# A tuned two-model kernel on one core: sixteen-row meta operands instead of zero-padded ones

## The chip, the core and the metric

The kernel runs on one core of a Trainium2 chip, as one program. The time is device microseconds of one execution, and the kernel before has three: 1527.17, 1524.31 and 1526.87 us, with a median of 1526.87 us. One more thing comes from an execution: the profile, a record of every instruction of it. The profiled execution is one that took 1527.17 us.

## The reference

The reference computes a first model of two layers (a convolution and gating mixer, then a dense or a mixture-of-experts feed-forward part) and feeds its 256 tokens to a second model of one layer. Only the second matters here. It puts 16 meta tokens ahead of the 256, and has two attentions over them:

```
meta = broadcast(meta_tokens); pad = zeros(112 rows)
h = concatenate([pad, meta, x])          # 112 + 16 + 256 rows
sb_q, sb_k, sb_v, sw_q, sw_k, sw_v, sb_z, sw_z, g_sb, g_sw = split(rms_norm(h) @ w_in)

# stick breaking, 8 heads of 64
z = q k^T * scale;  mask = (s < t) & valid(s)
log_1m = where(mask, log_sigmoid(z) - z, 0)
suffix = sum of log_1m over the keys behind s
w = where(mask, exp(log_sigmoid(z) + suffix), 0);  o_sb = w @ v

# sliding window of 128 with a sink, 16 query heads of 64 on 2 key heads
probs = softmax([masked q k^T * scale, sink])[..., :-1];  o_sw = probs @ v

merged = sigmoid(g_sb) * ((o_sb * silu(sb_z)) @ w_sb) + sigmoid(g_sw) * ((o_sw * silu(sw_z)) @ w_sw)
out = rms_norm(h + merged @ w_out)[:, 128:]
```

The 16 meta tokens are keys and values in both attentions: for every query in stick breaking, and for the first block of 128 queries in the sliding window. The 112 pad rows are never valid.

## The kernel before, in words

**Engines and order.** TensorE (PE), VectorE (DVE), ScalarE (ACT), GpSimd (POOL) and SyncE (SP) each run a list of instructions in the order in which the program writes them, and wait on semaphores. There is no scheduler: the order of the second model is what `second_tensor`, `second_vector` and `second_scalar` write. Weights come in chunks of 128 x 2048 numbers, `rawb`, which the SP queue loads three deep. ScalarE copies a chunk to `highb` in a shorter format (line 620), VectorE makes `lowb` as the difference (line 814), and TensorE multiplies by both parts in three products (`three`, lines 465 to 467). These three-product groups are the bulk of TensorE's work, and the attention's smaller products stand between them: a chunk's projection, then a piece of attention, then the next chunk.

**Rows of a product.** A matrix product on TensorE has a stationary operand (first argument after the output; a weight load, PEld in the profile, puts it into the array) and a moving one that streams past it. Both have as many partitions (rows) as there are terms in the sum. The profile writes the part of the array that a product takes as rows x columns: `128*128` is 128 terms and 128 outputs, `128*16` is 128 terms and 16 outputs, `64*128` is one head's 64 terms, `16*128` is 16 terms. A product of plain f32 operands is two records of the trace on each of PE and PEld; one on the shorter format is one record.

**The meta tokens.** Their values are 16 rows. `meta_v` holds the values of both attentions, and `sb_xm` holds the stick-breaking terms of meta keys against the 256 queries of two heads. Both tiles have 128 partitions, of which partitions 0 to 15 are written by the work (lines 653 to 663, 731, 853, 940). Partitions 16 to 127 are set to zero once, by two memsets on VectorE (lines 937 and 938, with a `step`, a wait of the engine for its own earlier instruction), so that products over all 128 rows give the right sums.

**Who reads them.** There are three places, all on TensorE:

- `sb_suffix(p)`, for each of four pairs of heads and each head r: three products with 128 outputs (lines 1155 to 1157), then three with 16 outputs into the meta rows (1159 with `sb_xm` moving, 1160 and 1161 with `sb_x` moving).
- `sb_output(p)`, for each pair and head: five products with 64 columns: line 1172 on `sb_x`, line 1173 on `sb_xm` and `meta_v`, lines 1174 and 1175 on `sb_x`, line 1176 on `sb_xm` and `meta_v`.
- `sw_output(h)`, for h = 0 to 3 (the first block of queries) and each of four heads: line 1255 with `meta_v` moving against 128 transposed probability rows in `pt`, then line 1258 on the real keys. For h = 4 to 7 line 1257 stands in place of 1255.

`pt` is filled by transposes of all 128 probability columns; those of columns 16 to 127 are zero for the meta block, since the mask put them at -1e30.

Of the kernel before, what the change touches and what calls it, by code (L numbers as in the profile page):

```python
# [14 lines left out]
F32 = mybir.dt.float32  # L15
# [3 lines left out]
ALU = mybir.AluOpType  # L19
ACT = mybir.ActivationFunctionType  # L20
AX = mybir.AxisListType

P = 128
T = 256
# [31 lines left out]
META = 16  # L56
HD = 64
SBH, SWH, KVH = 8, 16, 2
SBW = SBH * HD
SWW = SWH * HD  # L60
KVW = KVH * HD
# [54 lines left out]
def model_program(nc, a, out):  # L116
# [7 lines left out]
    def place(name, shape, dt, cursor=None):  # L124
        cur = at if cursor is None else cursor
        t = nc.alloc_sbuf_tensor_at(name, list(shape), dt, offset=cur[0])
        cur[0] += nbytes(shape, dt)
        return t
# [10 lines left out]
    spare = curb  # L139
# [23 lines left out]
    cur = [R0 + 16384]  # L163
    sig = place("sig", [P, CT, T], F32, [cur[0]])
    u = place("u", [P, NB, CC], F32, cur)
# [30 lines left out]
    cur = [R0]  # L196
# [5 lines left out]
    cur = [R0]  # L202
# [10 lines left out]
    cur = [R0 + 33792]  # L213
# [11 lines left out]
    cur = [nc.sbuf_usable_end // 32 * 32 - 2112]  # L225
# [8 lines left out]
    cur = [R0 + 22528]  # L234
# [22 lines left out]
    z_sw = place("z_sw", [P, NB, SWW], F32, spare)  # L257
    gsig = place("gsig", [P, 2, NB, D], F32, spare)
    qkv = place("qkv", [P, NB, SWW + 2 * KVW], F32, spare)
    meta_v = place("meta_v", [P, SBW + 2 * KVW], F32, spare)  # L260
    swkk = place("swkk", [P, NB, 2 * KVW], F32, spare)
    swkm = place("swkm", [META, 2 * KVW], F32, spare)
    rtmp = place("rtmp", [P, 8 * HD], F32, spare)
    assert spare[0] <= ring_end, (spare, ring_end)
    cur = [R0]
    sbqT = place("sbqT", [P, SBH // 2, T], F32, cur)
    sbkT = place("sbkT", [P, SBH // 2, TM], F32, cur)
    sb_x = place("sb_x", [P, 2, 2, 3 * P], F32, cur)
    sb_xm = place("sb_xm", [P, 2, 2 * T], F32, cur)
    sbv = place("sbv", [P, NB, SBW], F32, cur)  # L270
    swqT = place("swqT", [P, SWH // 2, T], F32, cur)
    swkT = place("swkT", [P, KVH, TM], F32, cur)
# [3 lines left out]
    pt = place("pt", [P, 4, 4 * P], F32, cur)  # L276
# [6 lines left out]
    one = place("one", [P, 1], F32, cur)  # L283
# [5 lines left out]
    cur = [R0]  # L289
# [8 lines left out]
    ps = nc.alloc_psum_tensor("ps", [P, 8, 512], F32)  # L298
# [215 lines left out]
    mv_filled, mv_read, half_filled, tile_read = sem("mv_filled"), sem("mv_read"), sem("half_filled"), sem("tile_read")  # L514
    col_filled, kt_made, qt_made = sem("col_filled"), sem("kt_made"), sem("qt_made")
    rope_q, rope_made, qk_filled, qk_act, qk_dve = sem("rope_q"), sem("rope_made"), sem("qk_filled"), sem("qk_act"), sem("qk_dve")
# [10 lines left out]
    upto, minus_ones = csec[:, 0:P], csec[:, P:2 * P]  # L527
# [77 lines left out]
    def second_scalar(act, n_items, prepare, norm_std, xt_high, finish):  # L605
        steps = [0]

        def step(ins):

            steps[0] += 1  # L610
            ins.then_inc(act_steps, 1)
            act.wait_ge(act_steps, steps[0])
# [35 lines left out]
        def sb_log(p):  # L648

            s, meta, u = SB_BANK[p % 2], SB_META[p % 2], p % 2  # L650
            act.wait_ge(sbz_filled, p + 1)
            nc.scalar.activation(sb_x[:, u, :, :], ps[:, s:s + 2, 0:3 * P], ACT.Abs)
            step(nc.scalar.activation(sb_xm[0:META, u, :], ps[0:META, meta, :], ACT.Abs))
            nc.scalar.activation(sb_x[:, u, :, :], sb_x[:, u, :, :], ACT.Exp, scale=-1.0)
            step(nc.scalar.activation(sb_xm[0:META, u, :], sb_xm[0:META, u, :], ACT.Exp, scale=-1.0))
            nc.scalar.activation(sb_x[:, u, :, :], sb_x[:, u, :, :], ACT.Ln, bias=one[:, 0:1]).then_inc(sb_log_made, 1)
            nc.scalar.activation(sb_xm[0:META, u, :], sb_xm[0:META, u, :], ACT.Ln, bias=one[0:META, 0:1]).then_inc(sb_log_made, 1)

        def sb_weights(p):
            s, meta, u = SB_BANK[p % 2], SB_META[p % 2], p % 2  # L660
            act.wait_ge(sbs_filled, p + 1)
            nc.scalar.activation(sb_x[:, u, :, :], ps[:, s:s + 2, 0:3 * P], ACT.Exp).then_inc(sb_w_made, 1)
            nc.scalar.activation(sb_xm[0:META, u, :], ps[0:META, meta, :], ACT.Exp).then_inc(sb_w_made, 1)

        def query_fill(n):
            act.wait_ge(qk_filled, n + 2)
# [61 lines left out]
        query_tile(3)  # L728
        sb_log(0)
        read(KV, 0)  # L730
        nc.scalar.activation(meta_v[0:META, SBW:], ps[0:META, FILL[0], 2 * KVW:4 * KVW], ACT.Copy).then_inc(mv_read, 1)
        read(KV, 1)
        high2(9)
        sb_log(1)
# [73 lines left out]
    def second_vector(dve, n_items, step, norm_sum, norm_apply, xt_low, add_last_item):  # L808
# [8 lines left out]
        def rotate(rows, src, heads, n):  # L817
            half = HD // 2
            v3 = src.rearrange("p (h d) -> p h d", h=heads)
            tmp = rtmp[0:rows, 0:heads * HD].rearrange("p (h d) -> p h d", h=heads)  # L820
            c, sn = (angle(n, k)[0:rows, :].rearrange("p (o d) -> p o d", o=1) for k in (0, 1))
            nc.vector.tensor_tensor(tmp[:, :, 0:half], v3[:, :, half:HD], sn[:, :, 0:half].to_broadcast([rows, heads, half]), ALU.mult)
            step(nc.vector.tensor_tensor(tmp[:, :, half:HD], v3[:, :, 0:half], sn[:, :, half:HD].to_broadcast([rows, heads, half]), ALU.mult))
            step(nc.vector.tensor_tensor(v3, v3, c.to_broadcast([rows, heads, HD]), ALU.mult))
            return nc.vector.tensor_tensor(v3, v3, tmp, ALU.add)

        def twice(target, src):
            return nc.vector.tensor_copy(target.rearrange("p (g u d) -> p g u d", g=KVH, u=2),
                                         src.rearrange("p (g o d) -> p g o d", g=KVH, o=1)
                                         .to_broadcast([target.shape[0], KVH, 2, HD]))  # L830

        def rope_keys():
            dve.wait_ge(second_landed, 48)
            dve.wait_ge(mv_read, 2)
            step(rotate(META, meta_v[0:META, SBW:SBW + KVW], KVH, 2))
            twice(swkm[:, :], meta_v[0:META, SBW:SBW + KVW]).then_inc(rope_made, 1)
            dve.wait_ge(tile_read, 4)
            for b in range(NB):
                step(rotate(P, qkv[:, b, SWW:SWW + KVW], KVH, b))
                twice(swkk[:, b, :], qkv[:, b, SWW:SWW + KVW]).then_inc(rope_made, 1)  # L840
# [7 lines left out]
        def sb_m(p):  # L848

            s, meta, u = SB_BANK[p % 2], SB_META[p % 2], p % 2  # L850
            dve.wait_ge(sb_log_made, 2 * p + 2)
            nc.vector.scalar_tensor_tensor(sb_x[:, u, :, :], ps[:, s:s + 2, 0:3 * P], 0.0, sb_x[:, u, :, :], ALU.max, ALU.add).then_inc(sb_m_made, 1)
            nc.vector.scalar_tensor_tensor(sb_xm[0:META, u, :], ps[0:META, meta, :], 0.0, sb_xm[0:META, u, :], ALU.max, ALU.add).then_inc(sb_m_made, 1)

        def sb_read(p):
            dve.wait_ge(sbo_filled, p + 1)
# [77 lines left out]
        xt_low(4, 0, V_BANKS)  # L934
        xt_low(4, 1, V_BANKS)
        low2(2)
        nc.vector.memset(sb_xm[:, :, :], 0.0)
        step(nc.vector.memset(meta_v[:, :], 0.0))
        dve.wait_ge(mv_filled, 1)
        nc.vector.tensor_copy(meta_v[0:META, 0:SBW], ps[0:META, 3, :]).then_inc(mv_read, 1)  # L940
        for c in range(3, 9):
            low2(c)
        sb_m(0)
# [98 lines left out]
    def second_tensor(pe, n_items, norm_transposes, last_item):  # L1042
# [106 lines left out]
        def sb_suffix(p):  # L1149

            s, meta, u = SB_BANK[p % 2], SB_META[p % 2], p % 2
            pe.wait_ge(sb_m_made, 2 * p + 2)
            for r in range(2):
                m0, m1 = sb_x[:, u, r, 0:T], sb_x[:, u, r, T:3 * P]
                nc.tensor.matmul(ps[:, s + r, 0:T], upto, m0, start=False, stop=False, **mmx)
                nc.tensor.matmul(ps[:, s + r, T:3 * P], upto, m1, start=False, stop=False, **mmx)
                nc.tensor.matmul(ps[:, s + r, P:T], minus_ones, m1, start=False, stop=True, **mmx)
                c = r * T
                nc.tensor.matmul(ps[0:META, meta, c:c + T], upto[:, 0:META], sb_xm[:, u, c:c + T], start=False, stop=False, **mmx)
                nc.tensor.matmul(ps[0:META, meta, c:c + T], minus_ones[:, 0:META], m0, start=False, stop=False, **mmx)  # L1160
                mm = nc.tensor.matmul(ps[0:META, meta, c + P:c + T], minus_ones[:, 0:META], m1, start=False, stop=True, **mmx)
            mm.then_inc(sbs_filled, 1)
# [78 lines left out]
        def sw_output(h):  # L1241
            b, g, half = half_step(h)
            pe.wait_ge(pt_act, h + 1)
            pe.wait_ge(pt_dve, h + 1)
            if h:
                pe.wait_ge(swo_made, h)
            else:
                pe.wait_ge(sb_w_made, 8)
            vc, mc = SWW + KVW + HD * g, SBW + KVW + HD * g
            for n in range(4):  # L1250
                slot, c = 2 * (h % 2) + n // 2, 2 * (n % 2) * P
                first = (h % 2) * 4 * HD + n * HD
                o = ps[:, PV_BANK, first:first + HD]
                if b == 0:
                    nc.tensor.matmul(o, pt[:, slot, c:c + P], meta_v[:, mc:mc + HD], start=True, stop=False)
                else:
                    nc.tensor.matmul(o, pt[:, slot, c:c + P], qkv[:, 0, vc:vc + HD], start=True, stop=False)
                mm = nc.tensor.matmul(o, pt[:, slot, c + P:c + 2 * P], qkv[:, b, vc:vc + HD], start=False, stop=True)
            mm.then_inc(pv_done, 1)
# [1376 lines left out]
```

## Time and profile before

| | |
|---|---|
| median of three runs | 1526.87 us (1524.31 to 1527.17) |
| profiled execution, own time | 1527.17 us |
| its span, first to last instruction | 1525.3 us |
| PE busy | 1478.5 us, 97% |
| DVE busy | 1118.5 us, 73% |
| ACT busy | 904.0 us, 59% |
| mean granted TensorE clock | 0.992 of full speed |

The span is 1.87 us shorter than the profiled execution's own time. The second model's attention lies between about 1240 and 1460 us of the span. A row of the timeline is: start in us from the span's start, length in us, engine, line, operation, output and inputs, shape, how many records were merged in the row, and in brackets how long the engine was idle before it and what ended that. "issue" is idle time for which the profile shows no one waited for. In a row of a weight load the releaser "issue" says that the load could have been given out earlier as far as semaphores go.

### The profile page before, as it was taken

How to read it: one execution, taken by the hardware profiler on the slowest of the kernel's cores; microseconds unless marked ns; L12 is line 12 of the kernel's file. 1: busy time of each engine (PE TensorE's matmuls, PEld its weight loads, DVE VectorE, ACT ScalarE, POOL GpSimd, SP SyncE). 2: the span in 40 equal slices, each digit the busy share in tenths (PEclk: the TensorE clock that was granted, in tenths of full speed). 3: DMA queues.
4: the chain of work that ended last, by engine and by line, in shares of the span. 5: the costliest groups of instructions: out<-in, count | busy, mean ns of one | idle time of the engine just before them, and what ended most of it. 6: DMA issues, size and time to landing. Idle time of an engine off the chain costs nothing.

```text
span 1525.3 us, 19266 instructions
## 1 busy us (share of the span) xinstructions
PE 1478.5 (97%) x7580; PEld 1251.6 (82%) x7580; DVE 1118.5 (73%) x977; ACT 904.0 (59%) x770; POOL 130.6 (9%) x118
## 2 busy tenths in 40 slices
PE   6999999999999999999999999999999999999998
PEld 6869999897777888888888888888878688778786
DVE  6986545379778888788887888978879964535555
ACT  5554343245656677776777767677667645444543
POOL 3600000054010000000000000000036110000000
PEclk9999999999998999999999999999999999999999
DMA  9358974353459999999999999999999744233241
GB/s 332 138 172 278 328 247 179 113 197 108 154 216 342 362 377 376 371 386 354 384 374 364 390 351 375 388 356 391 356 394 383 266 145 135 84 110 111 83 166 56
DMA packets 118810, 407.67 MB, mean 267 GB/s; under 512 B 5824, under 2 KB 31600, under 8 KB 118752
## 3 DMA queue, kind: packets, MB, share of 16 engines
q1 hardware_dynamic: 114576, 392.84, 70.5%
q0 software_dynamic: 3104, 10.22, 1.9%
q10 hardware_dynamic: 1072, 3.80, 0.6%
q8 instruction: 40, 0.66, 0.2%
q14 instruction: 18, 0.15, 0.0%
HBM read 400.02 MB, written 18.87 MB: 275 GB/s over the span
## 4 chain that ended last, share of the span: by engine, by line
PE 81%; DVE 11%; issue 3%; ACT 3%; DMA 2%; ACTq 0%; DVEq 0%; SPq 0%
PE ps L465 22%; PE ps L466 22%; PE ps L467 22%; DVE low L449 3%; DVE yT L1911 3%; DVE low L455 1%; PE ps L2588 1%; PE ps L2261 1%; ACT high L444 1%; DMA raw<-in_moe_wg 1%; PE ps L2223 1%; DMA raw<-in_moe_wu 1%; DVE xn L1848 1%; DMA raw<-in_moe_wd 1%; PE ps L1237 1%
## 5 line engine op out<-in xcount | busy, mean ns | idle before, releaser
L455 DVE TENSOR_TENSOR low<-raw,high 128x2816 fp32r<-128x2816 f32 (+1 forms) x168 | 522.5, 3126 | 100.1 <-ACT high L444 100.0
L444 ACT ACTIVATE high<-raw 128x2816 fp32r<-128x2816 f32 (+1 forms) x168 | 428.6, 2561 | 108.8 <-PE ps L467 56.8
L465 PE MATMUL ps<-high,xTm_hi 128*128 128x384 f32 (+2 forms) x1144 | 424.1, 371 | 13.5 <-DVE low L449 7.2
L466 PE MATMUL ps<-low,xTm_hi 128*128 128x384 f32 (+2 forms) x1144 | 419.4, 367 | 0.0
L467 PE MATMUL ps<-high,xTm_lo 128*128 128x384 f32 (+2 forms) x1144 | 419.2, 366 | 0.0
L449 DVE TENSOR_TENSOR low<-raw,high 128x2816 fp32r<-128x2816 f32 (+2 forms) x72 | 202.9, 2826 | 77.0 <-ACT high L438 76.9
L465 PEld LDWEIGHTS ps<-high,xTm_hi 128*128 128x128 f32 x1144 | 215.7, 189 | 48.4 <-DVE low L449 7.9
L467 PEld LDWEIGHTS ps<-high,xTm_lo 128*128 128x128 f32 x1144 | 215.8, 189 | 28.1
L466 PEld LDWEIGHTS ps<-low,xTm_hi 128*128 128x128 f32 x1144 | 215.7, 189 | 27.8
L438 ACT ACTIVATE high<-raw 128x2816 fp32r<-128x2816 f32 (+2 forms) x72 | 168.3, 2343 | 117.8 <-PE ps L467 101.8
L465 PE MATMUL ps<-high,eT_hi 128*128 128x512 f32 x352 | 142.8, 406 | 0.9 <-DVE low L455 0.8
L466 PE MATMUL ps<-low,eT_hi 128*128 128x512 f32 x352 | 139.2, 395 | 0.0
L467 PE MATMUL ps<-high,eT_lo 128*128 128x512 f32 x352 | 138.8, 394 | 0.0
L814 DVE TENSOR_TENSOR lowb<-rawb,highb 128x2048 fp32r<-128x2048 f32 x35 | 79.9, 2287 | 38.1 <-ACT highb L620 38.1
L620 ACT ACTIVATE highb<-rawb 128x2048 fp32r<-128x2048 f32 x35 | 66.8, 1911 | 59.9 <-PE ps L467 44.8
L467 PEld LDWEIGHTS ps<-high,eT_lo 128*128 128x128 f32 x352 | 66.1, 188 | 16.1
L465 PEld LDWEIGHTS ps<-high,eT_hi 128*128 128x128 f32 x352 | 66.2, 188 | 15.7 <-DVE low L455 1.9
L466 PEld LDWEIGHTS ps<-low,eT_hi 128*128 128x128 f32 x352 | 66.3, 188 | 13.6
L465 PE MATMUL ps<-highb,xTm_hi 128*128 128x512 f32 (+3 forms) x184 | 71.2, 387 | 0.0
L466 PE MATMUL ps<-lowb,xTm_hi 128*128 128x512 f32 (+3 forms) x184 | 70.1, 381 | 0.0
L467 PE MATMUL ps<-highb,xTm_lo 128*128 128x512 f32 (+3 forms) x184 | 69.6, 378 | 0.0
L1519 POOL TENSOR_SCALAR diag<-small,cols 128x128 f32<-128x128 f32 x62 | 63.3, 1039 | 23.8 <-DVE cols L1957 23.8
(408 smaller groups left out, 1796.8 us busy)
## 6 DMA issues: line engine op xcount, KB each, us to landing
raw<-in_moe_wg SPq DMA_DIRECT2D x64, 1408.0 KB, 8.3
raw<-in_moe_wu SPq DMA_DIRECT2D x64, 1408.0 KB, 9.3
raw<-in_moe_wd SPq DMA_DIRECT2D x48, 1536.0 KB, 8.5
rawb<-in_w_in SPq DMA_DIRECT2D x25, 1024.0 KB, 5.1
raw<-in_w_in SPq DMA_DIRECT2D x16, 1024.0 KB, 6.7
raw<-in_moe_wd SPq DMA_DIRECT2D x16, 1024.0 KB, 7.9
raw<-in_ffn_wg SPq DMA_DIRECT2D x8, 1408.0 KB, 7.7
raw<-in_ffn_wu SPq DMA_DIRECT2D x8, 1408.0 KB, 7.6
```

Of the source, the lines that this page charges most:

```text
L438: nc.scalar.activation(high[:, c % SPLITS, 0:n], raw[:, c % RAWS, 0:n], ACT.Copy).then_inc(hi_made, 1)
L444: nc.scalar.activation(high[:, j % SPLITS, 0:n], raw[:, j % RAWS, 0:n], ACT.Copy).then_inc(hi_made, 1)
L449: nc.vector.tensor_tensor(low[:, c % SPLITS, 0:n], raw[:, c % RAWS, 0:n], f(high[:, c % SPLITS, 0:n]), ALU.subtract).then_inc(lo_made, 1)
L455: nc.vector.tensor_tensor(low[:, j % SPLITS, 0:n], raw[:, j % RAWS, 0:n], f(high[:, j % SPLITS, 0:n]), ALU.subtract).then_inc(lo_made, 1)
L465: nc.tensor.matmul(out, xh, wh, start=first, stop=False)
L466: nc.tensor.matmul(out, xh, wl, start=False, stop=False)
L467: return nc.tensor.matmul(out, xl, wh, start=False, stop=last)
L620: nc.scalar.activation(highb[:, c % SPLITS, :], rawb[:, c % RAWSB, :], ACT.Copy).then_inc(bhi_made, 1)
L814: nc.vector.tensor_tensor(lowb[:, c % SPLITS, :], rawb[:, c % RAWSB, :], f(highb[:, c % SPLITS, :]), ALU.subtract).then_inc(blo_made, 1)
L1237: mm = nc.tensor.transpose(ps[:, PT_BANK, (2 * n + kb) * P:(2 * n + kb + 1) * P], prob[:, h % 2, 2 * second + n, kb * P:kb * P + P], ident)
L1519: ins = pool.tensor_scalar(diag[:, k, :], ident, w, None, ALU.mult)
L1911: ins = nc.vector.scalar_tensor_tensor(yT[:, t, :], src, w, yT[:, t, :], ALU.mult, ALU.add)
```

## The change

`sb_xm` and `meta_v` become tiles of 16 partitions. Every instruction that wrote partitions 0 to 15 writes the same elements, with the slice spelled in another way. The two memsets and the `step` behind them go, so the copy of line 940 no longer waits for VectorE's own counter. The readers now take 16 rows: the moving or stationary operand is the 16-row tile, and the partner is cut to its first 16 rows (`upto[0:META, 0:META]`, `pt[0:META, ...]`). In `sb_output` both operands come from the two tiles, so no line is changed there, but the products have 16 terms all the same. The tiles take as many bytes of each partition as before, so no other tile moves.

```
-    meta_v = place("meta_v", [P, SBW + 2 * KVW], F32, spare)
+    meta_v = place("meta_v", [META, SBW + 2 * KVW], F32, spare)
...
-    sb_xm = place("sb_xm", [P, 2, 2 * T], F32, cur)
+    sb_xm = place("sb_xm", [META, 2, 2 * T], F32, cur)
...
-            step(nc.scalar.activation(sb_xm[0:META, u, :], ps[0:META, meta, :], ACT.Abs))
+            step(nc.scalar.activation(sb_xm[:, u, :], ps[0:META, meta, :], ACT.Abs))
...
-        nc.vector.memset(sb_xm[:, :, :], 0.0)
-        step(nc.vector.memset(meta_v[:, :], 0.0))
         dve.wait_ge(mv_filled, 1)
-        nc.vector.tensor_copy(meta_v[0:META, 0:SBW], ps[0:META, 3, :]).then_inc(mv_read, 1)
+        nc.vector.tensor_copy(meta_v[:, 0:SBW], ps[0:META, 3, :]).then_inc(mv_read, 1)
...
-                nc.tensor.matmul(ps[0:META, meta, c:c + T], upto[:, 0:META], sb_xm[:, u, c:c + T], start=False, stop=False, **mmx)
+                nc.tensor.matmul(ps[0:META, meta, c:c + T], upto[0:META, 0:META], sb_xm[:, u, c:c + T], start=False, stop=False, **mmx)
                 nc.tensor.matmul(ps[0:META, meta, c:c + T], minus_ones[:, 0:META], m0, start=False, stop=False, **mmx)
...
-                    nc.tensor.matmul(o, pt[:, slot, c:c + P], meta_v[:, mc:mc + HD], start=True, stop=False)
+                    nc.tensor.matmul(o, pt[0:META, slot, c:c + P], meta_v[:, mc:mc + HD], start=True, stop=False)
```

Only VectorE's list of instructions changes in kind or order. Around the memsets, ahead of the second model's projections, it was this (`lowb` is the low part of a weight chunk, `xTm_lo` that of the transposed tokens, `mv_filled` says that TensorE has made the meta values):

```order
L1855 TENSOR_TENSOR xTm_lo<-ps,xTm_hi 128x4x128 [waits xt_hi] x4
L814 TENSOR_TENSOR lowb<-rawb,highb 128x2048 [waits bhi_made]
L937 MEMSET sb_xm 128x1024
L938 MEMSET meta_v 128x768
L940 COPY meta_v<-ps 16x512 [waits mv_filled,dve_steps]
L814 TENSOR_TENSOR lowb<-rawb,highb 128x2048 [waits bhi_made] x6
```

The two memsets went, and the copy moved up to where the first of them stood. In the changed kernel, whose lines behind the memsets have numbers smaller by two:

```order
L1853 TENSOR_TENSOR xTm_lo<-ps,xTm_hi 128x4x128 [waits xt_hi] x4
L814 TENSOR_TENSOR lowb<-rawb,highb 128x2048 [waits bhi_made]
L938 COPY meta_v<-ps 16x512 [waits mv_filled]
L814 TENSOR_TENSOR lowb<-rawb,highb 128x2048 [waits bhi_made] x6
```

Nothing else moved on VectorE. TensorE keeps its list, instruction for instruction. Within `sb_output(p)` it is the following five products twice, once for each head of the pair, before and after the change:

```order
L1172 MATMUL ps<-sbv,sb_x 128x64 [waits sb_w_made]
L1173 MATMUL ps<-meta_v,sb_xm 128x64
L1174 MATMUL ps<-sbv,sb_x 128x64
L1175 MATMUL ps<-sbv,sb_x 128x64
L1176 MATMUL ps<-meta_v,sb_xm 128x64
```

The position of these five stays; what differs is that the second and the fifth have 16 terms instead of 128.

## Rows read from the trace of the kernel before

**Rows 1.** The page: busy time of the engines, and the chain by engine.
```profile
PE 1478.5 (97%) x7580; PEld 1251.6 (82%) x7580; DVE 1118.5 (73%) x977; ACT 904.0 (59%) x770; POOL 130.6 (9%) x118
...
PE 81%; DVE 11%; issue 3%; ACT 3%; DMA 2%; ACTq 0%; DVEq 0%; SPq 0%
```

**Rows 2.** Stretches: PE, PEld, DVE, ACT, POOL busy (instructions), granted clock, DMA share, GB/s.
```profile
1284.00:1353.00 69.00, 68.90 (x371) 52.59 (x370) 28.46 (x34) 30.74 (x35) 0.00 (x0) 1.00 0.32 105
...
1378.00:1413.00 35.00, 35.00 (x208) 28.10 (x207) 16.87 (x32) 17.62 (x41) 0.00 (x0) 1.00 0.38 121
```

**Rows 3.** The longest of PE's two waits for another engine, 1230 to 1470 us.
```profile
PE ps L1237 <- ACT pt L685: 1.4, 2, 0.7
```

**Rows 4.** Timeline of DVE around the memsets, 1229 to 1242 us.
```profile
1232.79 0.91 DVE L937 MEMSET sb_xm<- 128x1024 f32 x1 [0.16 <-issue]
1233.81 0.70 DVE L938 MEMSET meta_v<- 128x768 f32 x1
1234.54 0.68 DVE L940 COPY meta_v<-ps 16x512 f32<-16x512 f32 x1
1239.30 2.29 DVE L814 TENSOR_TENSOR lowb<-rawb,highb 128x2048 fp32r<-128x2048 f32 x1 [4.08 <-ACT highb L620]
```

**Rows 5.** Timeline of weight loads at the first product behind the wait for mv_read.
```profile
1239.41 0.19 PEld L467 LDWEIGHTS ps<-highb,xTm_lo 128*128 128x128 f32 x1
1239.64 0.19 PEld L1114 LDWEIGHTS ps<-xTm_hi,highb 128*128 128x128 f32 x1
```

**Rows 6.** Timeline of matmuls in one sb_suffix, head 0 and start of head 1.
```profile
1284.71 0.39 PE L1157 MATMUL ps<-sb_x,csec 128*128 128x128 f32 x2
1285.03 0.60 PE L1159 MATMUL ps<-sb_xm,csec 128*16 128x256 f32 x2
...
1285.90 0.38 PE L1161 MATMUL ps<-sb_x,csec 128*16 128x128 f32 x2
1286.21 0.70 PE L1155 MATMUL ps<-sb_x,csec 128*128 128x256 f32 x2
1286.75 0.39 PE L1156 MATMUL ps<-sb_x,csec 128*128 128x128 f32 x2
```

**Rows 7.** Timeline of weight loads in sb_output(0), second and last product, sixteen records apart.
```profile
1294.25 0.30 PEld L1173 LDWEIGHTS ps<-meta_v,sb_xm 128*128 128x128 f32 x2
...
1296.04 0.30 PEld L1176 LDWEIGHTS ps<-meta_v,sb_xm 128*128 128x128 f32 x2
```

**Rows 8.** Timeline of matmuls at the 16-row transposes, 34.8 to 37.5 us.
```profile
35.19 0.28 PE L2248 MATMUL ps<-xTm_lo,high 128*128 128x256 f32 x1
35.31 0.28 PE L2249 MATMUL ps<-xTm_hi,low 128*128 128x256 f32 x1
35.52 0.66 PE L2305 MATMUL ps<-small,xm 16*128 16x16 f32 x8
```

**Rows 9.** Timeline of weight loads, 128-row and 64-row products of sw_scores(0).
```profile
1359.61 0.29 PEld L1221 LDWEIGHTS ps<-swkT,swqT 64*128 64x128 f32 x2 [0.23 <-issue]
1359.83 0.30 PEld L1222 LDWEIGHTS ps<-swkT,swqT 64*128 64x128 f32 x2
1360.25 0.10 PEld L1217 LDWEIGHTS ps<-swm,identb 128*128 128x128 bf16 x1
```

**Rows 10.** Timeline of matmuls behind a 16-output product: a projection's first two.
```profile
1288.47 0.50 PE L465 MATMUL ps<-highb,xTm_hi 128*128 128x512 f32 x1
1288.81 0.40 PE L466 MATMUL ps<-lowb,xTm_hi 128*128 128x512 f32 x1
```

**Rows 11.** Weight loads of transposes by form: busy us, mean ns, idle before.
```profile
L2305 PEld LDWEIGHTS ps<-small,xm 16*128 16x128 f32 x8 | 0.6, 136 | 0.1
L1186 PEld LDWEIGHTS ps<-small,swkk 128*128 128x128 f32 x4 | 0.4, 140 | 0.0
```

**Rows 12.** Matmul records of two changed lines by form, 1240 to 1480 us.
```profile
L1255 PE MATMUL ps<-meta_v,pt 128*128 128x64 f32 x32 | 6.0, 268 | 0.0
...
L1173 PE MATMUL ps<-meta_v,sb_xm 128*128 128x64 f32 x16 | 3.1, 275 | 0.0
```

More of the change, by code:

```diff
@@ L652, in sb_log @@
             nc.scalar.activation(sb_x[:, u, :, :], ps[:, s:s + 2, 0:3 * P], ACT.Abs)
-            step(nc.scalar.activation(sb_xm[0:META, u, :], ps[0:META, meta, :], ACT.Abs))
+            step(nc.scalar.activation(sb_xm[:, u, :], ps[0:META, meta, :], ACT.Abs))
             nc.scalar.activation(sb_x[:, u, :, :], sb_x[:, u, :, :], ACT.Exp, scale=-1.0)
-            step(nc.scalar.activation(sb_xm[0:META, u, :], sb_xm[0:META, u, :], ACT.Exp, scale=-1.0))
+            step(nc.scalar.activation(sb_xm[:, u, :], sb_xm[:, u, :], ACT.Exp, scale=-1.0))
             nc.scalar.activation(sb_x[:, u, :, :], sb_x[:, u, :, :], ACT.Ln, bias=one[:, 0:1]).then_inc(sb_log_made, 1)
-            nc.scalar.activation(sb_xm[0:META, u, :], sb_xm[0:META, u, :], ACT.Ln, bias=one[0:META, 0:1]).then_inc(sb_log_made, 1)
+            nc.scalar.activation(sb_xm[:, u, :], sb_xm[:, u, :], ACT.Ln, bias=one[0:META, 0:1]).then_inc(sb_log_made, 1)
         def sb_weights(p):
@@ L662, in sb_weights @@
             nc.scalar.activation(sb_x[:, u, :, :], ps[:, s:s + 2, 0:3 * P], ACT.Exp).then_inc(sb_w_made, 1)
-            nc.scalar.activation(sb_xm[0:META, u, :], ps[0:META, meta, :], ACT.Exp).then_inc(sb_w_made, 1)
+            nc.scalar.activation(sb_xm[:, u, :], ps[0:META, meta, :], ACT.Exp).then_inc(sb_w_made, 1)
         def query_fill(n):
@@ L730, in second_scalar @@
         read(KV, 0)
-        nc.scalar.activation(meta_v[0:META, SBW:], ps[0:META, FILL[0], 2 * KVW:4 * KVW], ACT.Copy).then_inc(mv_read, 1)
+        nc.scalar.activation(meta_v[:, SBW:], ps[0:META, FILL[0], 2 * KVW:4 * KVW], ACT.Copy).then_inc(mv_read, 1)
         read(KV, 1)
@@ L834, in rope_keys @@
             dve.wait_ge(mv_read, 2)
-            step(rotate(META, meta_v[0:META, SBW:SBW + KVW], KVH, 2))
-            twice(swkm[:, :], meta_v[0:META, SBW:SBW + KVW]).then_inc(rope_made, 1)
+            step(rotate(META, meta_v[:, SBW:SBW + KVW], KVH, 2))
+            twice(swkm[:, :], meta_v[:, SBW:SBW + KVW]).then_inc(rope_made, 1)
             dve.wait_ge(tile_read, 4)
@@ L852, in sb_m @@
             nc.vector.scalar_tensor_tensor(sb_x[:, u, :, :], ps[:, s:s + 2, 0:3 * P], 0.0, sb_x[:, u, :, :], ALU.max, ALU.add).then_inc(sb_m_made, 1)
-            nc.vector.scalar_tensor_tensor(sb_xm[0:META, u, :], ps[0:META, meta, :], 0.0, sb_xm[0:META, u, :], ALU.max, ALU.add).then_inc(sb_m_made, 1)
+            nc.vector.scalar_tensor_tensor(sb_xm[:, u, :], ps[0:META, meta, :], 0.0, sb_xm[:, u, :], ALU.max, ALU.add).then_inc(sb_m_made, 1)
         def sb_read(p):
```

## The prediction

> **What bounds the kernel now.** The page comes first: TensorE is busy for 97% of the span and holds 81% of the chain that ended last [rows 1]. The question for this change is whether that also holds where the meta operands are used. The stretches show it: from 1284 to 1353 us, with the stick-breaking products, PE is busy for 68.90 of 69.00 us, and from 1378 to 1413 us, with the first block of the sliding window, for 35.00 of 35.00 us [rows 2]. VectorE and ScalarE are busy for about half of either. The list of waits agrees: between 1230 and 1470 us PE's longest wait is 1.4 us in two pieces, behind a copy of ScalarE [rows 3]; the only other one is 0.3 us. The clock is 1.00 in both stretches. So a microsecond added to TensorE's sequence there is a microsecond of the kernel, and one taken from VectorE there is worth nothing unless it ends a wait of PE.
>
> **The removed memsets: 0 us.** They take 0.91 and 0.70 us, and with the gap between them the copy of line 940 starts 1.75 us later than the first memset [rows 4]. The copy would end at about 1233.5 instead of 1235.2 us. Two things hide this. TensorE's first product behind its wait for the copy loads weights at 1239.64 us, 0.23 us behind the load before it, the ordinary distance, so it was not waiting; it has some 4.4 us in hand [rows 5]. VectorE's next instruction, the low part of a weight chunk at 1239.30 us, was idle for 4.08 us before it, because of ScalarE's high part [rows 4], which itself waits for TensorE to free a slot. Both sides of the bound are 0 and -1.75 us, the latter if the copy did end a wait; I take 0. The smaller writes cost what they did, since they always covered 16 partitions.
>
> **What 16 rows do to one product.** The stream of columns is as long as before: 64 columns in `sb_output` and `sw_output`, 256 in `sb_suffix`. The weight load is of 128 columns as before, too. A 16-row transpose loads its weights in 136 ns and a 128-row one in 140 ns [rows 11], so fewer rows save nothing there.
>
> The Trainium skill says the same of weight loads ("TensorE: Matmul & The Clock Gate", section LDWEIGHTS): their time goes by the columns, not by the number of rows. By it the saving would be nil, and the trace agrees, with 136 against 140 ns.
>
> **What it does to the sequence.** This is the term that decides. In the trace a change of the form of the product leaves a gap on TensorE. Three forms stand in `sb_suffix` [rows 6]. Line 1157 is two records of 128 columns, 0.11 us each, started at 1284.71, so its stream is over at 1284.93; the 128*16 product that follows starts at 1285.03, a gap of 0.10 us. Its two products of 256 columns take 0.87 us, 0.43 each. Line 1161 starts at 1285.90 and streams until 1286.12; the next 128*128 product starts its load at 1286.21, a gap of 0.09 us. And its successor starts 0.54 us later, where 0.43 is the stream of such a product: the first load, 0.11 us, lay hidden under the preceding stream elsewhere, and here it could not. Behind such a change a projection's second record stands 0.34 us behind the first, where 0.23 is usual: 0.11 us again [rows 5, 10].
>
> Is a change in the number of rows of the same kind? Two places say yes. Ahead of the 16-row transposes a 128-row record starts at 35.31 us, and such a record takes 0.12 us; they start at 35.52, a gap of 0.09 [rows 8]. And between 64 rows and 128: four records load from 1359.61 us at 0.11 each, until 1360.05; the last of them streams 128 columns, 0.11 us, until 1360.16; the next load is at 1360.25, a gap of 0.09 [rows 9].
>
> In the Trainium skill this is a rule ("TensorEngine Tiling (Array Packing)", Key Properties): changing the tiling mode drains the TensorE. It speaks against this change. By it each alternation between 16 and 128 rows pays; without it the sum below would be 0. The trace agrees, with 0.09 us at each of the places just read.
>
> Now the price of one switch. In `sb_output` the loads set the pace: sixteen records from 1294.25 to 1296.04 us, 0.112 us each [rows 7], more than the 0.054 us in which 64 columns stream (256 columns take 0.215 per record [rows 6]). With a switch, the next load waits until the last 64 columns have streamed, 0.054, and for the gap, 0.09: **0.145 us** a switch. Where the product ahead of it is a projection, whose long stream hid the load, it is the gap and the load, 0.09 + 0.11 = 0.20 us.
>
> **The count.**
> - `sb_output`: the row counts of the five products are 128, 16, 128, 128, 16, and what follows has 128. That is 4 switches a head, 8 a pair, 32 in all (line 1173 has 16 records, which is 8 products, and line 1176 another 8 [rows 12]). 32 x 0.145 = 4.6 us.
> - `sw_output`, h = 0 to 3: 16, 128, 16, 128 and so on, behind a projection. That is one entry of 0.20 and 7 switches of 0.145, 1.2 us; times 4 = 4.9 us (line 1255 has 32 records, 16 products [rows 12]).
> - `sb_suffix`: line 1159 goes from 128*16 to 16*16. The switch ahead of it was there already; the one behind it, to line 1160, is new. Its load is of 16 columns only, so 0.10 us, as at the entry of [rows 6]: 8 x 0.10 = 0.8 us.
>
> The sum is 4.6 + 4.9 + 0.8 = 10.3 us. PE has no idle time there to absorb it, and the other engines, with half their time free, follow. Made against the profiled execution, which took 1527.17 us with a span of 1525.3, it gives 1537.5. That execution was the slowest of three, 0.3 us over their median; from the median the forecast is **1537.2 us**.
>
> Bounds of the term: the least is the gap alone at each of the 72 switches, 72 x 0.09 = 6.5 us; the most is gap and load at 64 of them and 0.11 at eight, 13.7 us. I take the middle value, because the row in which the load-bound pace is seen to restart [rows 9] fits it to 0.01 us.
>
> **Rivals.**
> 1. *No switch.* The array's form depends only on outputs, and a short sum is padded by the hardware, so nothing changes: 1526.9 us. For it: most gaps read above involve a change to 16 outputs. Against it: rows 8 and 9 have 128 outputs throughout.
> 2. *Faster.* The short load pays. The eight 16-row transposes are loading for 0.6 us together at 0.136 each [rows 11], so they follow each other by (0.6 - 0.14)/7 = 0.066 us, where `sb_output` has 0.112. If the 64 new 16-row load records (32 in each attention) had that pace, without a gap, it would be 64 x 0.046 = 2.9 us less, 1524.0; with the memsets' 1.75 us behind it, more. It decides once a switch costs under 0.04 us. Against it: loads of transposes are shorter whatever the rows [rows 11].
> 3. *Partly absorbed.* The sliding window's 4.9 us meet a wait that is not TensorE's: the scores, the maximum and the exponentials run on the other engines between the pieces, and only the stick-breaking part counts: 5.4 us, 1532.3. Against it: rows 2 and 3, where PE waits for nobody before 1413 us.
> 4. *Dearer.* Every switch costs gap and whole load: 13.7 us, 1540.6. For it: the rows with a long stream show 0.20 [rows 6, 10].
>
> **How the numbers follow.** Chances: the forecast 0.71, rival 1 0.09, rival 2 0.03, rival 3 0.09, rival 4 0.08. The forecast's own width is about 2.5 us either way, 1534.7 to 1539.7. The range takes in rivals 3 and 4 and leaves out the first two, 0.12: 1531.5 to 1541.0. Three executions of one kernel lie 2.9 us apart, 0.2%, which is about what can be told from no change. Slower by more than that is the forecast with rivals 3 and 4, 0.88; within it rival 1 with part of rival 2, 0.09; faster 0.03.
>
> **What would show it.** In the changed profile, lines 1173, 1176 and 1255 carry the form 16*128 and line 1159 is 16*16. The weight loads behind them stand idle for about 0.1 us with "issue" as their releaser. In `sb_output(0)` the loads of the second product and of the last start 1.79 us apart now [rows 7]; six switches lie between them, so it becomes 2.66. Each of `sw_output(0)` to `sw_output(3)` takes 1.2 us more, and `sw_output(4)` to `(7)`, whose products all have 128 rows, take what they took. PE's waits for others stay at 1.7 us, the copy of meta_v starts right behind the low part, and VectorE's idle time behind it grows by 1.75 us. I am wrong if the form changes and the distance between products doesn't, or if the added time in the stretches is there but the span is not longer.

## The result, and the profile after

The changed kernel takes 1552.6 us (median of four, 1546.03 to 1552.84) against 1526.17 us of the kernel before beside it: a ratio of 1.0167 with a 95% interval of 1.0137 to 1.0198. It is slower, as forecast, but by 26 us where 10.3 were forecast, and outside the range.

The first view is the table of stretches, as in [rows 2] (PE, PEld, DVE, ACT and POOL busy with instruction counts, granted clock, DMA share, GB/s), of the changed kernel:

```profile
1240.00:1284.00 44.00, 44.00 (x315) 38.44 (x313) 20.10 (x25) 23.62 (x30) 2.24 (x2) 1.00 0.50 165
1284.00:1353.00 69.00, 69.00 (x312) 49.35 (x311) 27.20 (x31) 26.84 (x33) 0.00 (x0) 0.90 0.25 79
1353.00:1378.00 25.00, 24.65 (x128) 19.23 (x126) 7.99 (x11) 8.73 (x16) 0.00 (x0) 1.00 0.31 102
1378.00:1413.00 35.00, 35.00 (x163) 26.14 (x164) 14.57 (x26) 13.45 (x35) 0.00 (x0) 0.78 0.28 89
1413.00:1447.00 34.00, 34.00 (x153) 25.61 (x152) 12.80 (x25) 13.71 (x36) 0.00 (x0) 0.88 0.24 80
```

PE is as full as before, but it gets less done: 312 instructions in 69 us where there were 371, and 163 in 35 us where there were 208 [rows 2]. The column behind the busy times tells why. The granted clock, which was 1.00 in both stretches of the kernel before, is 0.90 and 0.78. The engine ran at the lower of its two levels, 1.2 instead of 2.4 GHz, for part of them. The other two stretches of the kernel before, which [rows 2] leaves out, were at 1.00 too:

```profile
1353.00:1378.00 25.00, 24.76 (x136) 19.21 (x137) 13.33 (x22) 12.06 (x32) 0.00 (x0) 1.00 0.26 85
1413.00:1447.00 34.00, 32.63 (x185) 26.42 (x185) 17.77 (x26) 18.48 (x35) 0.00 (x0) 1.00 0.27 93
```

Closer up, on PE alone (PE busy and records, granted clock, DMA share, GB/s):

```profile
1284.00:1292.00 8.00, 8.00 (x38) 1.00 0.46 146
1292.00:1296.00 4.00, 4.00 (x23) 0.90 0.00 0
1296.00:1304.00 8.00, 8.00 (x28) 0.62 0.35 109
1304.00:1308.00 4.00, 4.00 (x21) 1.00 0.13 48
1388.00:1392.00 4.00, 4.00 (x22) 0.84 0.78 262
1392.00:1400.00 8.00, 8.00 (x30) 0.50 0.40 131
1400.00:1404.00 4.00, 4.00 (x17) 0.88 0.00 0
```

`sb_output(0)` lies in 1292 to 1295.5 us and `sw_output(0)` in 1388 to 1390.7. The clock is full until each of them, and falls at its end. What stands behind it pays. This is the timeline of matmuls in a projection after `sw_output(0)`:

```profile
1397.67 0.63 PE L467 MATMUL ps<-highb,xTm_lo 128*128 128x512 f32 x1
1398.10 0.63 PE L465 MATMUL ps<-highb,xTm_hi 128*128 128x512 f32 x1
1398.52 0.63 PE L466 MATMUL ps<-lowb,xTm_hi 128*128 128x512 f32 x1
```

Each 512-column record now takes 0.43 us from start to start, where [rows 5] has 0.23. A projection has no part in the change: the loss doesn't show in the changed products themselves.

The switches themselves came out as forecast. Weight loads of the changed `sb_output(0)`, whose forms are 16*128 now:

```profile
1292.39 0.29 PEld L1171 LDWEIGHTS ps<-meta_v,sb_xm 16*128 16x128 f32 x2
1292.75 0.30 PEld L1172 LDWEIGHTS ps<-sbv,sb_x 128*128 128x128 f32 x2
1292.97 0.30 PEld L1173 LDWEIGHTS ps<-sbv,sb_x 128*128 128x128 f32 x2
1293.34 0.29 PEld L1174 LDWEIGHTS ps<-meta_v,sb_xm 16*128 16x128 f32 x2
1293.70 0.30 PEld L1170 LDWEIGHTS ps<-sbv,sb_x 128*128 128x128 f32 x2
...
1295.01 0.37 PEld L1174 LDWEIGHTS ps<-meta_v,sb_xm 16*128 16x128 f32 x2
```

Two records and a switch take 0.36 us (1292.39 to 1292.75), four and a switch 0.59 (1292.75 to 1293.34). The model gave 0.365 and 0.59. From the second product's load to the last one's it is 2.62 us, where 1.79 stood before [rows 7] and 2.66 was forecast.

Nor did the memsets matter. Timeline of VectorE behind the same low part as in [rows 4]:

```profile
1230.35 0.67 DVE L938 COPY meta_v<-ps 16x512 f32<-16x512 f32 x1
1237.09 2.29 DVE L814 TENSOR_TENSOR lowb<-rawb,highb 128x2048 fp32r<-128x2048 f32 x1 [6.07 <-ACT highb L620]
```

The copy starts without the 1.75 us, and the idle time behind it grew from 4.08 to 6.07 us. PE's waits between 1230 and 1490 us are 1.4 and 0.3 us, as in [rows 3].

For the comparisons below one number per profile is handy: the time from the weight load of line 1114 (1112 in the changed kernel), the first product behind the wait for `mv_read`, to the end of the span. It leaves out the first 1240 us, whose length differs by a few us from one execution to the next without any change. For the kernel before it is 1525.3 - 1239.64 = 285.7 us; for the changed one 1550.2 - 1237.44 = 312.8. The attention and what follows it take 27.1 us more, of which 10.3 are accounted for by switches. The rest, 16.8 us, goes with the clock: if all work in the three slow stretches followed it, the loss would be an estimated 0.10 x 69 + 0.22 x 35 + 0.12 x 34 = 18.7 us, and part of the work (the gaps, for one) need not follow it. Each kernel has one profile, so differences of a microsecond or two in this number carry little; the timed executions are set beside it in the table below.

### The profile page after: what moved, and what is told of

Same layout as the page of the kernel before. It is cut to its first block, busy times and chain, and to the rows that moved or that the text cites. A ratio compares the mean times of both kernels' runs of the same rounds, so it can differ in the third digit from the quotient of the medians.

```text
span 1550.2 us, 19263 instructions
## 1 busy us (share of the span) xinstructions
PE 1504.0 (97%) x7580; PEld 1263.5 (82%) x7580; DVE 1116.3 (72%) x975; ACT 904.5 (58%) x770; POOL 134.9 (9%) x118
## 4 chain that ended last, share of the span: by engine, by line
PE 83%; DVE 11%; issue 2%; ACT 2%; DMA 2%; ACTq 0%; DVEq 0%; SPq 0%
PE ps L465 22%; PE ps L466 22%; PE ps L467 22%; DVE low L449 3%; DVE yT L1909 3%; PE ps L2586 1%; DVE low L455 1%; PE ps L2259 1%; DMA raw<-in_moe_wg 1%; ACT high L444 1%; PE ps L1235 1%; DMA raw<-in_moe_wu 1%; PE ps L1256 1%; DVE xn L1846 1%; PE ps L1222 1%
## 5 line engine op out<-in xcount | busy, mean ns | idle before, releaser
L465 PE MATMUL ps<-highb,xTm_hi 128*128 128x512 f32 (+3 forms) x184 | 74.8, 407 | 0.0
L466 PE MATMUL ps<-lowb,xTm_hi 128*128 128x512 f32 (+3 forms) x184 | 73.3, 398 | 0.0
```

What stands on the lines that cost most here:

```text
L465: nc.tensor.matmul(out, xh, wh, start=first, stop=False)
L466: nc.tensor.matmul(out, xh, wl, start=False, stop=False)
```

## The experiments

The questions: do the parts add up; is the clock lost by the gaps at the switches or by the short products; and can the price of a switch be won back in the kernel before? Code is shortened; the products and operands are those of the kernels. Ratios are to the kernel before, run beside each one on the same chip.

**Parts alone.** Each kernel is the one before, tiles padded and memsets in place, with 16 rows at one of the three readers:

```
-                vm = meta_v[:, c:c + HD]                    # sb_output; sb_xm likewise
+                vm = meta_v[0:META, c:c + HD]
...
-   nc.tensor.matmul(o, pt[:, slot, c:c + P], meta_v[:, mc:mc + HD], ...)          # sw_output
+   nc.tensor.matmul(o, pt[0:META, slot, c:c + P], meta_v[0:META, mc:mc + HD], ...)
...
-   ... upto[:, 0:META], sb_xm[:, u, c:c + T] ...                                  # sb_suffix
+   ... upto[0:META, 0:META], sb_xm[0:META, u, c:c + T] ...
```

> Only the stick-breaking outputs take 16 rows; sliding window and suffix keep their zero-padded 128 rows, and both memsets stay. Switch theory: 32 switches of 0.145 us, 4.6 us. Clock theory: the changed kernel also lost TensorE clock (granted 0.90 in 1284 to 1353 us, 0.78 and 0.88 behind it, against 1.00 before), so this one gives 4.6 us plus about 5 us of clock, and its granted clock falls below 1.00 only behind sb_output. If the loss comes only from the sliding window's part, it is 4.6 us and a clock of 1.00.

> Only the sliding window's outputs for h = 0 to 3 take 16 rows; the rest is as before. Switch theory alone: 4.9 us. With the clock: 4.9 plus about 9 us, some 14 us, and a granted clock near 0.8 in the 50 us behind the first sw_output. The sum of this and the stick-breaking run should be the whole 26 us if the parts don't help one another.

> Only line 1159 in sb_suffix takes 16 rows (16*16 instead of 128*16), memsets kept. Switch theory: 8 x 0.10 = 0.8 us. The changed kernel's excess of 26 us is 8.4 (stick-breaking outputs alone) and 14.7 (sliding window alone); 3 us are left for this part, so with its effect on the clock up to +3 us.

Measured: the stick-breaking outputs alone 1533.92 us, ratio 1.0050 (1.0033 to 1.0067); the sliding window alone 1540.22 us, 1.0089 (1.0069 to 1.0108); the suffix alone 1526.96 us, 1.0002 (0.9993 to 1.0012). In the number per profile they are 291.8, 301.2 and 286.4 us, so +6.1, +15.5 and +0.7; in the medians of the timed executions +8.4, +14.7 and +0.4. The suffix's +0.7 fits its 0.8 us of switches, with a clock of 1.00, but by time it isn't told apart from no change. The stick-breaking part costs 4.6 and some clock (0.98 in 1284 to 1380 us): 1.5 us in its profile, 3.8 by the medians, where I had put about 5. The sliding window costs three times its 4.9. Together they make 22.3 of 27.1 us by the profiles and 23.5 of 26.4 by the medians. In the profiles the clock from 1284 to 1380 us is 0.93 with all three and 0.98 or more with each alone, so it looks as if the parts lower it more in company, but by time the difference is within the intervals.

**The readers alone.** All three readers with 16 rows, but the 128-partition tiles and the two memsets kept.

> The changed kernel with the two memsets (and 128-partition tiles) left in; the readers take 16 rows. Theory: memsets are hidden, so this equals the changed kernel, about +26 us against before, within its own spread. If the memsets were worth their 1.75 us, +28.

Measured: 1551.11 us, ratio 1.0160 (1.0145 to 1.0176), and 312.7 us in the number per profile, against 312.8. The memsets are worth nothing that shows, and the loss is all in the readers. The clock repeats too: 0.90, 1.00, 0.78 and 0.88 in the four stretches, as in the changed kernel.

**Sixty-four rows.** The same, with `[0:64]` at all three readers.

> All three places take 64 of the zero-padded rows instead of 16: as many switches of the array's form, four times the rows. If the gaps at the switches cost the clock, the time is that of the changed kernel, +26 us against before. If the empty rows of the array (less work per product) cost it, the loss of clock shrinks and the time lies nearer to +10 us.

Measured: 1547.79 us, ratio 1.0131 (1.0111 to 1.0151), 309.7 us, +24.0. Four times the rows bring back 3 us, and all of it late. In the first two slow stretches the clock (last column but two) is the changed kernel's 0.90 and 0.78, and only the third has 0.97 where that had 0.88:

```profile
1284.00:1353.00 69.00, 69.00 (x312) 0.90 0.24 79
1378.00:1413.00 35.00, 35.00 (x164) 0.78 0.27 90
1413.00:1447.00 34.00, 34.00 (x170) 0.97 0.23 80
```

So the loss isn't in proportion to the rows left out. This leans to the gaps, but doesn't settle it, since 64 rows are still half of 128.

**As many switches, no short product.** The kernel before, with a tiny product ahead of each start of an accumulation, in `sb_output` and for b = 0 in `sw_output`:

```
+                nc.tensor.matmul(o0[0:META, 0:META], ident[0:META, 0:META], ident[0:META, 0:META], start=True, stop=True, **mmx)
                 nc.tensor.matmul(o0, sb_x[:, u, r, 0:P], v0, start=True, stop=False)
```

> All real products keep 128 rows, as before; ahead of each group that starts an accumulation in sb_output and in sw_output (h = 0 to 3) stands one extra product of 16 rows by 16 outputs by 16 columns, whose result is overwritten. So there are as many switches as in the changed kernel (32 and 32), and no real product is short. Switch theory without clock: about +9.5 us. If gaps cost the clock: about +25 us, with granted clock below 0.9 in the same stretches. If short rows of the real products cost it: +9.5 us and clock 1.00.

Measured: 1534.64 us, ratio 1.0052 (1.0035 to 1.0069), 296.8 us, +11.1. By the medians it is +9.2, about the 9.5 of the switches alone; the profiled execution, at 1537.21 us, was the slowest of its four. Weight loads of its `sw_output(0)`:

```profile
1384.00 0.11 PEld L1257 LDWEIGHTS ps<-small 16*16 16x16 f32 x2 [0.36 <-issue]
1384.14 0.30 PEld L1258 LDWEIGHTS ps<-meta_v,pt 128*128 128x128 f32 x2
1384.36 0.30 PEld L1261 LDWEIGHTS ps<-qkv,pt 128*128 128x128 f32 x2
1384.73 0.10 PEld L1257 LDWEIGHTS ps<-small 16*16 16x16 f32 x2
1384.87 0.30 PEld L1258 LDWEIGHTS ps<-meta_v,pt 128*128 128x128 f32 x2
```

One head takes 1384.00 to 1384.73, 0.73 us. The changed kernel has this for the same head:

```profile
1387.97 0.29 PEld L1253 LDWEIGHTS ps<-meta_v,pt 16*128 16x128 f32 x2 [0.36 <-issue]
1388.33 0.30 PEld L1256 LDWEIGHTS ps<-qkv,pt 128*128 128x128 f32 x2
1388.70 0.29 PEld L1253 LDWEIGHTS ps<-meta_v,pt 16*128 16x128 f32 x2
```

Again 0.73 us (1387.97 to 1388.70): two switches, as much gap, the same pace. What differs is the rows at work between the gaps: both products have 128 here, and the tiny one stands beside them. And the granted clock of the tiny kernel, PE alone, where the changed one has 0.84, 0.50 and 0.88:

```profile
1384.00:1388.00 4.00, 4.00 (x33) 1.00 0.81 262
1388.00:1396.00 8.00, 8.00 (x46) 1.00 0.41 133
1396.00:1400.00 4.00, 4.00 (x30) 1.00 0.00 0
1292.00:1300.00 8.00, 8.00 (x46) 0.80 0.00 1
```

In the sliding window it is 1.00 throughout. So gaps of this size and number don't take the clock there by themselves. Behind `sb_output(0)`, the last row, it is 0.80 once. That one dip can't be put down to the gaps for certain: the same profile has another from 1140 to 1150 us, where nothing was added and the kernel before has 1.00.

```profile
1140.00:1150.00 10.00, 8.19 (x32) 0.83 1.02 415
```

Nor do the four timed executions show a loss: their clock over the whole span is 0.993 on average, as for the kernel before beside them.

The Trainium skill, in "TensorE: Matmul & The Clock Gate" (section A second HAM failure mode: psum-queue depth-cycling), tells of a kernel in which frequent micro-idles of the engine between groups of products made the clock swing. In the sliding window here two gaps a head left it at 1.00, so for these gaps the measurement decides; whether the single 0.80 in 1292 to 1300 us is of that kind, no run here shows.

**Short products, few switches.** The changed kernel with its 16-row products put together: in `sb_output(p)` the four of 16 rows first and then the six of 128, and likewise in `sw_output`.

```
-            for n in range(4):        # 16 rows, 128 rows, 16 rows, 128 rows, ...
+            for n in range(4):        # all four of 16 rows
+                nc.tensor.matmul(o(n), pt[0:META, ...], meta_v[:, mc:mc + HD], start=n == 0, stop=False, **mmx)
+            for n in range(4):        # then all four of 128 rows
+                nc.tensor.matmul(o(n), pt[:, ...], qkv[:, b, vc:vc + HD], start=False, stop=True, **mmx)
```

> The changed kernel with its 16-row products put together: in sb_output(p) the four 16-row products first, then the six of 128 rows; in sw_output(h), h = 0 to 3, the four 16-row ones first. Switches fall from 64 to 16 there. By the gaps alone: 16 x 0.145 to 0.20 plus the suffix's 0.8 is 3.1 to 4.0 us over before. If rows cost the clock by themselves, its granted clock still falls below 1.00 behind the outputs and it is slower than that; if it takes gaps and short rows together, the clock comes back.

> The changed kernel with its 16-row products put together, as in the grouped 16-row run, but with one start of the accumulation per bank, so that the sums are the reference's. Same products and shapes, so the same time: +3 to +4 us against before and a granted clock of 1.00 behind the outputs. A clock below 0.95 there would say that the earlier run was an exception.

The first of the two has `start=True` at each of the four 16-row products. All its products have the right shapes, but part of the meta sum is lost: its output has a relative error of 0.25, since the second start in a bank of PSUM (the memory in which products are summed) drops what an unfinished neighbour had. The other differs from it only in the starts, and has the reference's sums. Measured: 1530.13 us, ratio 1.0021 (1.0011 to 1.0032), and 1530.52 us, ratio 1.0040 (1.0024 to 1.0055); 289.1 and 289.2 us, so +3.4 and +3.5 where 3.1 to 4.0 were worked out (by the medians +3.5 and +4.5). And the clock of the second:

```profile
1284.00:1380.00 96.00, 95.65 (x507) 1.00 0.30 98
1380.00:1480.00 100.00, 98.62 (x536) 1.00 0.32 106
```

It is 1.00. The same 16-row products that cost 27 us when they alternate cost 3.5 when they don't. So short products don't take the clock by themselves either. In this kernel it took both: gaps, and few rows at work between them. That need not be two conditions. Gaps and missing rows both lower the work that the array does per microsecond, and the runs can't tell a loss that follows that one quantity from one that needs each of the two.

**Fewer switches in the kernel before.** Its own small products change form too. Here they are sorted by form, with 128 padded rows kept: in `sb_scores` both heads' 64-row products, then the masks, then the 16-output ones; in `sb_suffix` and `sw_scores` the same idea.

```
             for r in range(2):
                 nc.tensor.matmul(ps[:, s + r, 0:T], sbkT[rows, p, 0:P], ...)           # 64*128
                 nc.tensor.matmul(ps[:, s + r, T:3 * P], sbkT[rows, p, P:T], ...)
+            for r in range(2):
                 nc.tensor.matmul(ps[:, s + r, 0:P], identb[:, :], sbm[:, :], ...)      # 128*128
                 nc.tensor.matmul(ps[:, s + r, T:3 * P], identb[:, :], sbm[:, :], ...)
+            for r in range(2):
                 mm = nc.tensor.matmul(ps[0:META, meta, r * T:r * T + T], ...)          # 128*16
```

> The kernel before, with its own changes of form put together: in sb_scores both heads' 64-row products, then the 128-row mask products, then the two 16-output ones; in sb_suffix the two heads' 128-output products, then their six 16-output ones; in sw_scores both mask products ahead of the 64-row ones. Same products, same operands, 128 zero-padded rows kept. By the switch price of 0.145 to 0.20 us: sb_scores saves 3 of 6 switches in four pairs, sb_suffix 2 of 4, sw_scores 2 of 4 in eight steps, together 12 + 8 + 16 = 36 switches, 5 to 7 us faster than before. If the gap is not a price of the switch but of these small products as such, no change.

> The kernel before with only sb_scores grouped. The grouped kernel gained 10.8 us where 36 switches at 0.145 to 0.20 us give 5 to 7. Theory: the two heads' 64-row products, now back to back, run side by side in the two halves of the array, as the trace of the grouped kernel shows (four records in the time of two). Then sb_scores saves 12 switches, 1.7 to 2.4 us, and 4 x 0.6 us of overlap, 4.1 to 4.8 us in all. Without overlap: 1.7 to 2.4.

> The grouped kernel (36 switches fewer than before) with one more step: for the last two pairs, whose sb_scores stands right behind a sb_suffix that ends on 16-output products, the 16-output products come first, then the 64-row ones, then the masks. That saves 2 of 4 switches twice, 4 x 0.15 to 0.20: 0.6 to 0.8 us faster than the grouped one, so 11 to 12 us faster than the kernel before. If switches between forms other than by rows are free here, it equals the grouped one, -10.8 us.

Measured: all three places sorted, 1515.81 us against 1526.61, ratio 0.9930 (0.9917 to 0.9944), 275.0 us, -10.7. `sb_scores` alone: 1522.54 us, 0.9976 (0.9966 to 0.9986), 281.5 us, -4.2 (by the medians -3.4). With the last step: 1514.95 us, 0.9932 (0.9918 to 0.9946), 274.5 us; its 0.5 us over the sorted kernel is in the profile, but within the intervals it is not told apart. All are faster than both kernels of this case.

The gain was larger than the switches, and the timeline of matmuls of the first `sb_scores` in the sorted kernel shows what else there was:

```profile
1262.77 0.71 PE L1141 MATMUL ps<-sbqT,sbkT 64*128 64x256 f32 x4
1263.31 0.40 PE L1142 MATMUL ps<-sbqT,sbkT 64*128 64x128 f32 x4
1263.63 0.23 PE L1144 MATMUL ps<-sbm,identb 128*128 128x128 bf16 x1
```

Line 1141 now is four records, of both heads, in the 0.54 us from 1262.77 to 1263.31. In the kernel before one head's two records take the same time. These are its rows at the same place:

```profile
1263.38 0.70 PE L1141 MATMUL ps<-sbqT,sbkT 64*128 64x256 f32 x2
1263.92 0.38 PE L1142 MATMUL ps<-sbqT,sbkT 64*128 64x128 f32 x2
1264.23 0.23 PE L1143 MATMUL ps<-sbm,identb 128*128 128x128 bf16 x1
...
1264.98 0.70 PE L1141 MATMUL ps<-sbqT,sbkT 64*128 64x256 f32 x2
```

1263.38 to 1263.92 for one head, and the second one starts at 1264.98. One head reads rows 0 to 63 and the other 64 to 127, and back to back they run side by side. From the first record of line 1141 to the projection behind it (1264.93 there, 1266.59 in the kernel before) it is 2.16 instead of 3.21 us, and at the other three pairs 2.15 or 2.16 instead of 3.20: 4.2 us together, the gain in the profile of `sb_scores` alone. The same happens in `sw_scores`. Its first step takes 1.73 us in the sorted kernel (1353.39 to 1355.12), where 2.37 stood before (1359.29 to 1361.66). That is 0.64 us for two switches of 0.145 to 0.20; eight such steps would be 5.1 us, an estimate, and with the 4.2 leave 1.4 of the 10.7 us for the eight switches of `sb_suffix`.

This is the row tiling of the Trainium skill ("TensorEngine Tiling (Array Packing)", Key Properties): different tiles can load and multiply in parallel. The trace agrees, with four records in the 0.54 us of two.

**The changed kernel, its surroundings sorted.** Outputs alternate as in the change; `sb_scores`, `sb_suffix` and `sw_scores` are sorted.

> The changed kernel, outputs alternating between 16 and 128 rows as they do, with sb_scores, sb_suffix and sw_scores grouped. These save some 10.8 us by themselves in the kernel before. If the clock is lost by the outputs alone, the loss of some 15 us stays and it is +26 - 11 = +15 us against before. If the loss needs the gaps around the outputs too, the clock comes back in part and it lies between 0 and +8 us.

Measured: 1530.42 us, ratio 1.0029 (1.0013 to 1.0046), 291.6 us, +5.9. It lies where the second reading put it: 21.2 us less than the changed kernel, while the same sorting is worth 10.7 in the kernel before. The clock, against 0.90, 1.00, 0.78 and 0.88:

```profile
1284.00:1353.00 69.00, 69.00 (x339) 0.95 0.28 94
1353.00:1378.00 25.00, 24.65 (x144) 0.93 0.26 85
1378.00:1413.00 35.00, 35.00 (x192) 1.00 0.37 120
1413.00:1447.00 34.00, 33.31 (x184) 0.95 0.29 94
```

So the loss behind the outputs depends on the pieces next to them, which the change did not touch. Sorting took gaps out of these pieces and also put heads side by side, and the run doesn't tell which of the two brought the clock back. The stretch from 1353 us has 0.93 where the changed kernel had 1.00: most of the loss is gone, but some now lies where that kernel had none.

In one table: from the profiles, the time from line 1114's first load to the end and its difference to before, then the difference of the medians of the timed executions, then the granted clock in 1284 to 1380 and 1380 to 1480 us of the profile:

| kernel | us | diff | medians | clock | clock |
|---|---|---|---|---|---|
| before | 285.7 | | | 1.00 | 1.00 |
| changed | 312.8 | +27.1 | +26.4 | 0.93 | 0.88 |
| 16 rows at the readers, memsets kept | 312.7 | +27.0 | +24.5 | 0.93 | 0.88 |
| 64 rows | 309.7 | +24.0 | +22.3 | 0.93 | 0.91 |
| sliding window alone | 301.2 | +15.5 | +14.7 | 1.00 | 0.88 |
| stick-breaking outputs alone | 291.8 | +6.1 | +8.4 | 0.98 | 1.00 |
| suffix alone | 286.4 | +0.7 | +0.4 | 1.00 | 1.00 |
| tiny products, none short | 296.8 | +11.1 | +9.2 | 0.98 | 1.00 |
| 16 rows, put together | 289.2 | +3.5 | +4.5 | 1.00 | 1.00 |
| changed, surroundings sorted | 291.6 | +5.9 | +4.4 | 0.95 | 0.98 |
| before, sorted | 275.0 | -10.7 | -10.8 | 1.00 | 1.00 |

The timed executions bear the clock out by another road, since each has its mean granted clock over the whole span. It is 0.983 on average in the changed kernel and 0.993 in the kernel before: one hundredth of 1552 us, an estimated 16 us, where 16.8 are to be explained. With the sliding window alone it is 0.0062 lower than in the kernel beside it, some 9.5 us, where 14.7 - 4.9 = 9.8 are left over the switches; with the stick-breaking outputs alone 0.0024, some 3.7 us, where 8.4 - 4.6 = 3.8 are left.

## Why the prediction was right or wrong

- *What bounds the kernel:* right. PE is full in the stretches and all added time reached the end.
- *Memsets 0 us:* right; 312.7 with and 312.8 us without them. VectorE's idle time grew by 1.99 us, 1.75 forecast.
- *Weight load and stream of a short product unchanged:* right, at the full clock. The forms read 182 ns (16*128) against 192 ns for the load, and the distances show no gain.
- *Price of a switch, 0.145 us, 0.20 behind a projection:* right. 0.36 and 0.59 us against a computed 0.365 and 0.59; suffix +0.7 for 0.8; 16 rows put together +3.5 for 3.1 to 4.0.
- *The count, 72 switches, and their sum of 10.3 us:* right as the price of the switches at full clock. The tiny kernel, with 64 of them (9.5 us), has +9.2 by the medians; its profile has +11.1, and the 1.6 us over are its 8 us at a clock of 0.80.
- *The sum as the whole effect:* **wrong, and this is the step that failed.** I had read the clock of 1.00 in both stretches [rows 2] and carried it over as a constant into a kernel that uses the array less. That step had no bound, no rival and no chance. In its place the runs show 16.8 us: a granted clock of 0.90, 0.78 and 0.88 in three stretches, and a projection's record at 0.43 instead of 0.23 us while it is low. Even the dearest rival, 13.7 us for the switches, stayed inside the same assumption, and the range of 1531.5 to 1541.0 with it.
- *Rival 1, no switch, and rival 2, a faster load:* fell with the 16*128 rows and their gaps. *Rival 3, partly absorbed:* fell; the sliding window's part cost three times its switches. *Rival 4:* the gap and the whole load are paid only behind a long stream, as assumed.
- *What would show it:* the forms, the idle times, the waits and 2.66 us (2.62 measured) held. `sw_output(4)` to `(7)` took what they took, and so, at full clock, did what lies between them: `sw_output(4)` and `(5)` start 10.55 us apart in both kernels. The products of `sw_output(0)` to `(3)` also kept the forecast pace. The sign that would have told the miss is the distance between these: from the start of `sw_output(0)` to that of `(4)` it is 57.5 us where 42.2 stood, and only 4.9 of the 15.2 us were forecast.

Open is what exactly sets the loss off, and why it varies: the 36 executions of the changed kernel on record lie between 1545.1 us, with a mean clock of 0.988, and 1561.8 us, with 0.976. On the whole the longer ones have the lower clock, and even the shortest is some 8 us over the forecast. The runs tell which kernels lose the clock, not what sets it off.

## What to carry to other kernels

Cutting a zero-padded operand to its true rows saved nothing here, on products whose pace is set by columns and weight loads, and cost a gap of about 0.09 us plus the unhidden stream or load wherever it made neighbouring products differ in form. So sort small products by form before trimming them, and put products on different row halves back to back. When a change lowers what the array does per microsecond, the granted clock of the stretch is a term of the sum: give it a rival of its own, and price it by how much slower the dense work behind would run.

## What the hardware showed that was not expected

- Gaps at full rows (sliding window of the tiny kernel, clock 1.00) and 16-row products without gaps (1.00) each kept the clock; the two together had 0.78 in 1378 to 1413 us, with 16 rows and with 64. The padded rows held zeros in the kernel before and the clock was 1.00, so it was not the values in them.
- Two heads' 64-row f32 products on opposite halves of the array ran side by side when nothing stood between them: four records in 0.54 us where two had taken it.
- A second `start=True` in one PSUM bank dropped the partial sum of an unfinished neighbour range (a relative error of 0.25 in the output); with one start per bank, the same order of products kept it.
